# Six transpose groups of a hybrid encoder layer: TensorE transposes replaced by VectorE 32x32 blocks and a round trip through HBM

### What does this kernel compute?

```python
h = rms_norm(x, norm_g[l]) * (1 + scale[:, None]) + shift[:, None]
proj = h @ w_in[l]                                   # 2048 x 13824
...                                                  # split into the three branches, their gates z and the merge gates
y_pool = multiscale_pool(pool_u, ...) * jax.nn.silu(pool_z)
y_attn = window_attention(q, k, v, attn_sink[l]) * jax.nn.silu(attn_z)
y_conv = conformer_conv(conv_a, conv_b, ...) * jax.nn.silu(conv_z)     # ends in a 1024 x 1024 product, conv_pw
g_pool, g_attn, g_conv = jnp.split(jax.nn.sigmoid(gates), 3, axis=-1)
merged = (g_pool * (y_pool @ w_branch_pool[l])
          + g_attn * (y_attn @ w_branch_attn[l])
          + g_conv * (y_conv @ w_branch_conv[l]))
x = x + gate[:, None] * (merged @ w_out[l])          # gate: one third of silu(c) @ w_ada + b_ada
return rms_norm(x, final_g)
```

### Which lines change?

The six groups no longer go through TensorE. VectorE transposes each block of 128 tokens x 512 columns in squares of 32x32 (two instructions a group) into `blocks`. GpSimd's queue stores `blocks` to HBM in four transfers, one for every 32 partitions, in runs of 32 floats, waits for them, and loads the group back in two transfers with channels on the partitions, over the place the block came from. ScalarE and VectorE then make the high and low parts from SBUF. The groups go one after the other through this queue. The loads of `x_res`, `gate_rows` and `final_rows` on the same queue are moved: `x_res` after the second group, `final_rows` after the sixth. The gate rows take two halves of a PSUM bank in turn.

```diff
+TURNS = 6
...
+    blocks = [at(f"blocks{s}", [P, 4, 4, TH, QUAD], F32, (176 + 4 * s) * KB) for s in range(2)]
+    scratch = [nc.dram_tensor(f"turned_{g}", (QUAD, 4, 4 * TH, 4, QUAD), F32, kind="Internal").ap() for g in range(TURNS)]
...
+        def by_tiles(bank_):
+            return bank_[:, :].rearrange("p (t s) -> p t s", t=4)
+
+        def turned_tiles(g):
+            return by_channels(g) if g >= 2 else zs_conv[g][:, :, :].rearrange("p h (t s) -> p (h t) s", t=2)
+
+        def high_tiles(j):
+            return act_h[:, 4 * j:4 * j + 4, :].rearrange("p (q t) s -> p q t s", q=2)
+
+        def low_tiles(j):
+            return act_l[:, 4 * j:4 * j + 4, :].rearrange("p (q t) s -> p q t s", q=2)
+
+        def by_channels(g):
+            if g < 2:
+                return zs_conv[g][:, :, :].rearrange("p h c -> p (h c)").rearrange("p (q t s) -> p q t s", q=2, t=2)
+            return merged[:, :, bass.ts(g - 2, COLS)].rearrange("p q (t s) -> p q t s", t=2)
...
-            pool.wait_ge(used, END["pw1"])
+            def turn(g):
+
+                pool.wait_ge(blocks_ready, g + 1)
+                for a_ in range(4):
+                    pool.dma_start(scratch[g].rearrange("j b n a i -> j (b n) a i")[:, :, a_, :],
+                                   blocks[g % 2][QUAD * a_:QUAD * (a_ + 1), :, :, :, :].rearrange("j b t h i -> j (b t h) i")
+                                   ).then_inc(blocks_stored, 16)
+                pool.wait_ge(blocks_stored, 16 * 4 * (g + 1))
+                rows = scratch[g].rearrange("j b (q n) a i -> q b j (n a i)", q=2)
+                for q in range(2):
+                    pool.dma_start(by_channels(g)[:, q, :, :].rearrange("p t s -> p (t s)"), rows[q]
+                                   ).then_inc(turned[g], 16)
+
+            turn(0)
+            turn(1)
             pool.dma_start(x_res[:, :, :], x_rows).then_inc(x_res_loaded, 16)
-            pool.dma_start(final_rows[:, :], a["final_g"].partition_broadcast(P)).then_inc(final_loaded, 16)
-            pool.wait_ge(y_t, 4)
+            pool.wait_ge(y_ready, 6)
             pool.dma_start(gate_rows[:, :], a["b_ada"][0, 2 * D_MODEL:3 * D_MODEL].partition_broadcast(P)
                            ).then_inc(gate_b_loaded, 16)
+            for g in range(2, TURNS):
+                turn(g)
+            pool.dma_start(final_rows[:, :], a["final_g"].partition_broadcast(P)).then_inc(final_loaded, 16)
...
-                if m in (111, 113):
-                    b = (m - 111) // 2
-                    spread(y_h[:, 4 * b:4 * b + 4, :], by_tiles((pa, pb)[b]), y_t, 3 + b, y_high)
+                if m in (115, 116):
+                    b = m - 115
+                    spread(y_h[:, 4 * b:4 * b + 4, :], turned_tiles(b), turned[b], 16 * 2, y_high)
...
-                if m in (131, 133, 135, 137):
-                    j = (m - 131) // 2
-                    spread(act_h[:, 4 * j:4 * j + 4, :], by_tiles((pb, pb, pa, pb)[j]), y_t, 5 + j, y_high)
+                if m in (131, 133, 136, 138):
+                    j = (131, 133, 136, 138).index(m)
+                    act.wait_ge(used, END["gc3"])
+                    spread(high_tiles(j), turned_tiles(2 + j), turned[2 + j], 16 * 2, y_high)
...
+            def turn_blocks(g, src):
+
+                for h in range(TH):
+                    last = nc.vector.transpose(blocks[g % 2][:, :, :, h, :].rearrange("p b t i -> p t b i"),
+                                               src[:, h, :].rearrange("p (t b j) -> p t b j", t=4, b=4))
+                last.then_inc(blocks_ready, 1)
...
-                if m in (112, 114):
-                    b = (m - 112) // 2
-                    low_halves(5 + b, y_h[:, 4 * b:4 * b + 4, :], y_l[:, 4 * b:4 * b + 4, :], (pa, pb)[b])
+                if m == 112:
+                    for b in range(2):
+                        dve.wait_ge(*freed(f"pw{b}"))
+                        turn_blocks(b, zs_conv[b][:, :, :])
+                if m in (116, 117):
+                    b = m - 116
+                    low_halves(5 + b, y_h[:, 4 * b:4 * b + 4, :], y_l[:, 4 * b:4 * b + 4, :], turned_tiles(b))
+                if m in (122, 124, 134, 136):
+                    j = (122, 124, 134, 136).index(m)
+                    dve.wait_ge(merged_ready, 9 + j)
+                    turn_blocks(2 + j, merged[:, :, bass.ts(j, COLS)])
                 if m in (113, 119, 125, 131):
                     dve.wait_ge(sums_high, (m - 113) // 6 + 1)
                     nc.vector.tensor_tensor(gate_low[:, :], gate_sums[:, :], gate_high[:, :].bitcast(F32), ALU.subtract
                                             ).then_inc(sums_low, 1)
-                if m in (116, 122, 128, 134):
-                    q = (m - 116) // 6
+                if m in (121, 122, 128, 134):
+                    q = (121, 122, 128, 134).index(m)
                     dve.wait_ge(gate_rows_mm, q + 1)
                     dve.wait_ge(gate_b_loaded, 16)
                     row = gate_rows[:, bass.ts(q, COLS)]
-                    nc.vector.tensor_tensor(row, row, pa[:, 0:COLS], ALU.add).then_inc(gate_added, 1)
-                if m in (131, 133, 135, 137):
-                    j = (m - 131) // 2
-                    tiles = slice(4 * j, 4 * j + 4)
-                    low_halves(7 + j, act_h[:, tiles, :], act_l[:, tiles, :], (pb, pb, pa, pb)[j])
+                    nc.vector.tensor_tensor(row, row, pa[:, bass.ts(q % 2, COLS)], ALU.add).then_inc(gate_added, 1)
+                if m in (131, 133, 137, 138):
+                    j = (131, 133, 137, 138).index(m)
+                    low_halves(7 + j, high_tiles(j), low_tiles(j), turned_tiles(2 + j))
...
-                if m in (111, 113):
-                    b = (m - 111) // 2
-                    pe.wait_ge(*freed(f"pw{b}"))
-                    if b:
-                        pe.wait_ge(y_ready, 4)
-                    else:
-                        pe.wait_ge(var_ready, 2)
-                    transpose4((pa, pb)[b], block_of(zs_conv[b]), y_t)
                 if m in (114, 120, 126, 132):
                     q = (m - 114) // 6
                     pe.wait_ge(sums_low, q + 1)
-                    if q:
-                        pe.wait_ge(gate_added, q)
+                    if q < 2:
+                        pe.wait_ge(var_ready, 2)
                     else:
-                        pe.wait_ge(y_ready, 5)
-                    nc.tensor.matmul(pa[:, 0:COLS], ones_high[:, :], gate_high[:, :], start=True, stop=False)
-                    nc.tensor.matmul(pa[:, 0:COLS], ones_high[:, :], gate_low[:, :], start=False, stop=True
+                        pe.wait_ge(gate_added, q - 1)
+                    row = pa[:, bass.ts(q % 2, COLS)]
+                    nc.tensor.matmul(row, ones_high[:, :], gate_high[:, :], start=True, stop=False)
+                    nc.tensor.matmul(row, ones_high[:, :], gate_low[:, :], start=False, stop=True
                                      ).then_inc(gate_rows_mm, 1)
-                if m in (131, 133, 135, 137):
-                    j = (m - 131) // 2
-                    pe.wait_ge(merged_ready, 9 + j)
-                    if j == 2:
-                        pe.wait_ge(gate_added, 4)
```

More of the change, by code:

```diff
@@ L291, in program @@
         merged_ready = sem("merged_ready")
+        blocks_ready, blocks_stored = sem("blocks_ready"), sem("blocks_stored")
+        turned = [sem(f"turned_{g}") for g in range(TURNS)]
         gate_summed, gate_rows_mm, gate_added = sem("gate_summed"), sem("gate_rows_mm"), sem("gate_added")
@@ L474, in spread @@
                 nc.scalar.activation(dst, src, ACT.Copy).then_inc(signal, 1)
-            def by_tiles(bank_):
-                return bank_[:, :].rearrange("p (t s) -> p t s", t=4)
             act.wait_ge(c_loaded, 16)
@@ L773, in low_halves @@
                 dve.wait_ge(y_high, number)
-                nc.vector.tensor_tensor(dst_l, src[:, :].rearrange("p (t s) -> p t s", t=4),
-                                        dst_h.bitcast(F32), ALU.subtract).then_inc(y_ready, 1)
+                nc.vector.tensor_tensor(dst_l, src, dst_h.bitcast(F32), ALU.subtract).then_inc(y_ready, 1)
+            def turn_blocks(g, src):
[3 more added lines that the diff above has]
+                last.then_inc(blocks_ready, 1)
             def inverse_root(root, var, tmp, number):
@@ L1543, in _ @@
                     pe.wait_ge(sums_low, q + 1)
-                    if q:
-                        pe.wait_ge(gate_added, q)
-                    else:
-                        pe.wait_ge(y_ready, 5)
-                    nc.tensor.matmul(pa[:, 0:COLS], ones_high[:, :], gate_high[:, :], start=True, stop=False)
-                    nc.tensor.matmul(pa[:, 0:COLS], ones_high[:, :], gate_low[:, :], start=False, stop=True
+                    if q < 2:
+                        pe.wait_ge(var_ready, 2)
+                    else:
+                        pe.wait_ge(gate_added, q - 1)
+                    row = pa[:, bass.ts(q % 2, COLS)]
```

(10 more changed lines are left out.)

### What does the profiler show before the change?

One profiled execution on the slowest core, in us unless ns is written; L12 is line 12 of the kernel. 1 busy time (PEld: TensorE's weight loads), 2 busy tenths in 40 slices (PEclk: granted clock), 3 DMA queues, 4 the chain that ended last, 5 costly groups with the idle time before them and its releaser, 6 DMA issues.

```text
span 941.5 us, 10294 instructions
## 1 busy us (share of the span) xinstructions
PE 910.7 (97%) x4211; PEld 732.5 (78%) x4211; DVE 702.5 (75%) x793; ACT 420.3 (45%) x387; POOL 9.2 (1%) x26
## 2 busy tenths in 40 slices
PE   1999999999999999999999999999999999999996
PEld 1668677888888888888877777888888888888885
DVE  4768796878968777767778786685687988865783
ACT  3435252645344334444375655447434443444332
POOL 2000000000000000000000000000000000000000
PEclk9999999999999999999999999999999999999999
DMA  9999999855446556555545456657879998965512
GB/s 339 387 387 386 374 328 387 317 182 179 150 161 208 198 181 200 201 179 179 181 136 175 138 157 148 207 172 155 267 242 396 374 335 275 352 209 190 182 45 89
DMA packets 108207, 220.01 MB, mean 234 GB/s; under 512 B 3857, under 2 KB 3937, under 8 KB 107392
## 3 DMA queue, kind: packets, MB, share of 16 engines
q1 hardware_dynamic: 106768, 213.15, 66.6%
q0 software_dynamic: 1104, 5.42, 1.5%
q10 hardware_dynamic: 288, 0.79, 0.2%
HBM read 217.24 MB, written 2.10 MB: 233 GB/s over the span
## 4 chain that ended last, share of the span: by engine, by line
PE 87%; DVE 5%; DMA 4%; ACT 2%; issue 1%; SPq 0%; DVEq 0%; ACTq 0%
PE acc_odd L1245 12%; PE acc_odd L1247 12%; PE acc_odd L1246 12%; PE acc_even L1245 12%; PE acc_even L1247 12%; PE acc_even L1246 12%; DMA raw<-in_w_in 2%; PE side_a L1245 2%; PE side_a L1247 2%; PE side_a L1246 2%; DVE gate_sums L1088 1%; DMA x_tok<-in_x 1%; PE side_b L1294 1%; DVE ada_sums L804 1%; DVE wl L758 1%
## 5 line engine op out<-in xcount | busy, mean ns | idle before, releaser
L758 DVE TENSOR_TENSOR wl<-raw,wh 128x2048 fp32r<-128x2048 f32 x148 | 338.2, 2289 | 148.3 <-ACT wh L466 147.9
L466 ACT ACTIVATE wh<-raw 128x2048 fp32r<-128x2048 f32 x148 | 282.0, 1913 | 263.9 <-PE acc_odd L1247 105.5
L1245 PE MATMUL acc_even<-wh,act_h 128*128 128x512 f32 x432 | 170.5, 395 | 0.6 <-DVE act_l L853 0.6
L1245 PE MATMUL acc_odd<-wh,act_h 128*128 128x512 f32 x432 | 169.8, 393 | 0.0
L1247 PE MATMUL acc_even<-wh,act_l 128*128 128x512 f32 x432 | 168.3, 390 | 0.0
L1246 PE MATMUL acc_odd<-wl,act_h 128*128 128x512 f32 x432 | 168.2, 389 | 0.0
L1247 PE MATMUL acc_odd<-wh,act_l 128*128 128x512 f32 x432 | 168.2, 389 | 0.0
L1246 PE MATMUL acc_even<-wl,act_h 128*128 128x512 f32 x432 | 168.2, 389 | 0.0
L973 DVE SCALAR_TENSOR_TENSOR conv_slots<-conv_slots,taps 128x256 f32<-128x256 f32 x240 | 100.2, 478 | 0.2
L1245 PEld LDWEIGHTS acc_even<-wh,act_h 128*128 128x128 f32 x432 | 81.1, 188 | 20.5 <-issue 3.8
L1245 PEld LDWEIGHTS acc_odd<-wh,act_h 128*128 128x128 f32 x432 | 81.1, 188 | 18.9 <-issue 2.2
(11 more groups left out here) (288 smaller groups left out, 916.8 us busy)
## 6 DMA issues: line engine op xcount, KB each, us to landing
raw<-in_w_in SPq DMA_DIRECT2D x106, 1024.0 KB, 5.1
raw<-in_w_ada SPq DMA_DIRECT2D x48, 1024.0 KB, 8.9
raw<-in_w_out SPq DMA_DIRECT2D x16, 1024.0 KB, 5.0
raw<-in_w_branch_pool SPq DMA_DIRECT2D x8, 1024.0 KB, 5.0
raw<-in_w_branch_attn SPq DMA_DIRECT2D x16, 512.0 KB, 6.7
raw<-in_w_branch_conv SPq DMA_DIRECT2D x8, 1024.0 KB, 6.5
raw<-in_conv_pw SPq DMA_DIRECT2D x4, 1024.0 KB, 6.6
x_tok<-in_x SPq DMA_DIRECT2D x2, 1024.0 KB, 9.0
```

Of the source, the lines that this page charges most:

```text
L466: nc.scalar.activation(wh[:, m % RING], raw[SLOT_OF[g]][:, :, :], ACT.Copy).then_inc(high_done, 1)
L758: nc.vector.tensor_tensor(wl[:, m % RING], raw[SLOT_OF[load_of(m)]][:, :, :], wh[:, m % RING].bitcast(F32), ALU.subtract).then_inc(raw_don ...
L1245: nc.tensor.matmul(sums, xh, wh[:, slot, i, :], start=begin, stop=False)
```

### How fast was the old version?

| what | value |
|---|---|
| time, median of 3 | 943.31 us (943.17 to 943.73) |
| span of the profiled execution | 941.5 us |
| TensorE busy | 910.7 us (97%) |
| VectorE busy | 702.5 us (75%) |
| ScalarE busy | 420.3 us (45%) |
| DMA, mean | 234 GB/s |
| DMA share of the 16 engines, 710 to 760 us | 1.02 to 1.05 in each 10 us |
| DMA share, 840 to 860 us | 0.59 to 0.63 |
| VectorE busy, 690 to 830 us | 7.0 to 9.8 us of each 10 us |
| one `wh` split on ScalarE | 1913 ns |
| one high half of a merged block on ScalarE | 1026 ns |

### What was expected?

TensorE, busy almost without a gap from 690 us, was taken to set the time. 943.3 - 5.2 (transposes) + 1 (gate rows) + 7 (last merged block) + 3 (other blocks) = 949.1 us; predicted 949 us, range 940 to 966.

### Did it help?

Run time went up by 2.5%.

| | before | after |
|---|---|---|
| time, median | 943.25 us | 966.89 us (965.03 to 968.59) |
| ratio | | 1.0248, 95% interval 1.0236 to 1.0260 |
| span of the profiled execution | 941.5 us | 966.0 us |
| TensorE busy | 910.7 us (97%) | 911.4 us (94%) |
| VectorE busy | 702.5 us | 710.0 us |

The account below looks back on a forecast made before the run.

Parts of the forecast that it names:

- TensorE's six groups of 0.87 us, 5.2 us: Late stretch from 690 us: six groups of eight transposes leave TensorE, giving back 5.2 us.
- the forecast's 11: Costs set against the transposes saved: 1 us at gate rows, 7 us at the last merged block, 3 us for other blocks.
- The full queues, with the two conv blocks in series: Blocks other than the last: more room, but queues full from 710 to 760 us and conv blocks in series; 3 us added.
- VectorE's transposes in its idle time: Twelve block transposes, 0.6 to 0.7 us each, about 8 us, mostly in idle time; about 1 us shows at gate rows.
- No room for the last merged block: Last merged block, sums ending at 844.29 us: 7.7 us left for a 15 us round trip; TensorE waits about 7 us.
- The round trip itself: Each group's stores, loads and transposes: 10 to 18 us, likeliest 15 us.
- The way to 940 us: Strongest way to the other side: round trip 9 us, only 1.5 us of waiting left, 940 us; faster given 0.18.

### Why the forecast had the direction right and the size wrong

The forecast was 949 us with a range of 940 to 966; the kernel took 966.9 us. The direction was right, and TensorE's six groups of 0.87 us, 5.2 us, are gone from its row. The price of that was 28.8 us (23.6 + 5.2) instead of the forecast's 11.

**The main cause.** The round trip runs through DMA engines that were already full or nearly so (a share of 1.03 from 730 to 760 us in the kernel before, 0.90 with VectorE's transposes added), and its own transfers keep the weights waiting. This is shown by a ladder of kernels, in which TensorE makes all transposes until the last row:

| kernel | time | step |
|---|---|---|
| before | 943.2 us | |
| + VectorE's twelve block transposes, read by nobody | 949.5 us | +6.3 |
| + the 36 transfers of the round trip, read by nobody | 959.5 us | +10.0 |
| + `x_res` and `gate_rows` loaded behind the first two groups | 963.7 us | +4.2 |
| the change: TensorE's transposes gone (-5.2 us), the blocks waited for | 966.9 us | +3.2 |

The transfers are the largest step: 10 us without a computing engine waiting for what they bring. With them the tiles loaded between 730 and 760 us landed after 10.8 us in the median, without them after 5.1 us; from 790 to 820 us it was 9.9 against 5.7, in the other stretches of 30 us between 700 and 880 us the difference was at most 1.7 us. They are 6.3 MB more on 220, but the time that the packets of GpSimd's queue take rises from 1.5 to 4.5% of the 16 engines' time, by some 29 us (4.5% of 955.7 less 1.5% of 947.7). The chain of the kernel of 959.5 us shows how that reaches TensorE: a weight tile took 15.3 us to land, its split on ScalarE and VectorE came late, the gate sums stand behind the split in VectorE's order, and TensorE's product that spreads these sums waited for them. The profiled executions of the two kernels differ by 8.0 us: TensorE's waits at gate rows rise by 5.3, from 4.7 to 10.0 us, and most of the rest is products at 0.43 instead of 0.23 us behind these waits.

The last step is 8.4 us of waiting for blocks (3.2 + 5.2), worked out as a difference and not measured apart. The sizes belong to this order: moving the large loads alone, in the kernel before, cost 6.6 us, not 4.2. Two rungs change a little more than they say. The second also has the moved steps of the gate rows and the later load of `final_rows`. With the same moved steps, the large loads moved and no block transposes TensorE did not wait at the first and third gate rows, where it waits 2.5 and 2.3 us on the second rung, so these waits belong to the transposes. On the third rung `final_rows` comes later still.

**The full queues, with the two conv blocks in series, priced at 3 us.** This term was mis-sized most. The profile before had shown it: the DMA share was 1.02 to 1.05 in every 10 us from 710 to 760 us. In this stretch the added transfers were paid for with weight loads (the engines moved 317 GB/s from 730 to 760 us with them and without them); the forecast priced the path of the round trip and not what it displaces. Measured: 10 us for the transfers and 4 us for the moved loads, for which the forecast had no term. The Trainium skill, page "DMA: Bandwidth & Descriptors", section "Queues, rings and completion order", says that each DMA engine takes turns between the queues that have work, a packet at a time. The landing of the weights, 10.8 us with the transfers and 5.1 us without, agrees with that.

**VectorE's transposes in its idle time, priced at 1 us.** The time of one was right (0.68 to 0.69 us measured, 0.6 to 0.7 estimated), its price was not: 6.3 us. VectorE was busy 17.8 of the 20 us between 780 and 800 us in the kernel before, and TensorE's gate rows wait for its sums in order. With the transposes alone TensorE waited 4.7 us at two gate rows, and products behind the first of these waits went at 0.43 instead of 0.23 us.

**No room for the last merged block, priced at 7 us.** A wait of that size came (9.1 us), but for the block before the last. The forecast took the room of one block from the step that reads it and skipped that its halves are made in order with the weight splits. ScalarE stood 11.5 us for this block with a weight split behind it, and VectorE had that weight's low part to make before the block's low half. With the last block given back to TensorE the time was 968.6 us, no better, and the wait was 11.8 us. That the size came out near the forecast is therefore in part luck. The round trip itself was under-sized a little: 17.6 us where 15 was called likeliest.

**The way to 940 us, by short stores that land as fast as long ones.** Stores of 4 KB runs instead of 128 bytes landed after 3.6 instead of 4.4 us, and the kernel took 973.8 us. So short stores landed nearly as fast as long ones, as that way asks, but the round trip was not 9 us for it (17.6 us with the short ones), and most of the time was lost elsewhere. The Trainium skill, page "DMA: Bandwidth & Descriptors", section "Specifications", gives 512 bytes as the least transfer for full rate. That was no limit that the time felt here; the measurement decides.

**What explains it only in part.** ScalarE's 10.3 us at the second conv block stopped the issue of weight loads for 10 us (742.43 to 752.54 us), and looks like the cause in the chain. But with ScalarE and VectorE taking the conv blocks three steps later the kernel took 973.0 us: ScalarE no longer waited for them, but stood 18.6 us for three weight tiles, and TensorE waited 13.0 us for the first block's low half, whose turn came behind those tiles. That the moved load of `x_res` alone was to blame falls too: loaded first, as before the change, it left the time at 967.8 us.

The slow products behind the waits add some 6 us to the 23.7 us that TensorE waits in the kernel after: 0.43 us each, with a granted clock of 0.81 of full from 770 to 780 us, after 9.2 us of waiting.

### What carries over to other kernels?

Where the DMA share is near 1, price an added transfer by what it takes from the loads in flight, and look at how long those take to land; here each 0.87 us piece of TensorE work that was moved to memory cost some 4 us more than it gave back (23.6 us for six). A kernel with the traffic, and with nobody waiting for it, separates contention from latency in one run, if the work that makes the traffic is also run without it (here VectorE's transposes, 6.3 us). When work goes to an engine that another one follows in order, check each wait that hangs on that engine's later results, not its share of idle time.

### What was not expected of the hardware?

The run length of the stores hardly mattered: 32 times longer runs saved 0.8 us of landing, and the profile counts 112624 packets with either length. GpSimd's issue of four stores fell from 3.1 to 2.0 us, and the loads back, whose form was the same, landed later (8.6 instead of 6.5 us). Twelve transposes of 128x512 on VectorE took 7.7 us and cost 6.3 us of the kernel's time, though VectorE was busy only 75% of the whole. With the transfers of the round trip the DMA engines were busier from 730 to 760 us, a share of 1.06 instead of 0.90, and moved no more: 317 GB/s both times.
